# Giving back the high half of a weight slot apart from the whole slot in a two-block fp32 model

### What does this kernel compute?

```python
x = x + jnp.square(jax.nn.relu(h2 @ w_ff1[i] + b_ff1[i])) @ w_ff2[i] + b_ff2[i]    # first block, each of 2 layers
...
p = x @ w_in                                           # second block, even_mixer
...
h = jax.nn.gelu(jnp.einsum('md,mkd->mk', xb, exp_u[ib]).astype(F32), approximate=False)
coef = (gb * h).astype(xb.dtype)
return jnp.einsum('mk,mkd->md', coef, exp_v[ib])       # peer_ffn
```

### Which lines change?

A new semaphore `hi_used` is raised by the last product of a tile that reads `w_hi`. ScalarE's split waits for it and for the `lo_ready` of the slot's earlier tile, in place of `tile_used`. The splits of VectorE and GpSimd, which write `w_lo`, now wait for `tile_used` themselves.

```diff
             def mm2(dst, lh, ll, rh, first):
                 nc.tensor.matmul(dst, lh, rh, start=first, stop=False)
-                nc.tensor.matmul(dst, ll, rh, start=False, stop=False)
+                return nc.tensor.matmul(dst, ll, rh, start=False, stop=False)
...
-                                mm2(psum[2 * (c % 2) + t][:, :], hi[:, ki, ts], lo[:, ki, ts], w_hi[:, k % SPLIT, ws], ki == 0)
+                                by_hi = mm2(psum[2 * (c % 2) + t][:, :], hi[:, ki, ts], lo[:, ki, ts], w_hi[:, k % SPLIT, ws], ki == 0)
+                        if TT - 1 in group:
+                            by_hi.then_inc(hi_used, 1)
                         pe.wait_ge(lo_ready, base + (k + 1))
...
                 if free:
-                    act.wait_ge(tile_used, base + (k - 1))
+                    act.wait_ge(lo_ready, base + (k - 1))
+                    act.wait_ge(hi_used, base + (k - 1))
                 nc.scalar.activation(w_hi[:, k % SPLIT, :], raw[:, k % RAW, :], ACT.Copy).then_inc(hi_ready, 1)
...
                 dve.wait_ge(hi_ready, base + (k + 1))
+                if base + k >= SPLIT:
+                    dve.wait_ge(tile_used, base + (k - 1))
                 nc.vector.tensor_tensor(w_lo[:, k % SPLIT, :], raw[:, k % RAW, :], w_hi[:, k % SPLIT, :].bitcast(F32), ALU.subtract).then_inc(lo_ready, 1)
...
             pool.wait_ge(hi_ready, k + 1)
+            if before[k] is not None:
+                pool.wait_ge(tile_used, before[k] + 1)
...
                     done += 1
+                    if done == 2 * UNITS:
+                        ins.then_inc(hi_used, 1)
                     if done == 3 * UNITS:
                         ins.then_inc(tile_used, 1)
...
                 if before[k] is not None:
-                    act.wait_ge(tile_used, before[k] + 1)
+                    wait_lo(act, before[k])
+                    act.wait_ge(hi_used, before[k] + 1)
                 A.activation(hi_of(k), raw[:, k % RAW, :], ACT.Copy).then_inc(hi_ready, 1)
...
                 dve.wait_ge(hi_ready, k + 1)
+                if before[k] is not None:
+                    dve.wait_ge(tile_used, before[k] + 1)
                 V.tensor_tensor(lo_of(k), raw[:, k % RAW, :], hi_of(k).bitcast(F32), ALU.subtract).then_inc(lo_ready, 1)
```

More of the change, by code:

```diff
@@ L300, in __init__ @@
         self.lo_ready = sem("lo_ready")
+        self.hi_used = sem("hi_used")
         self.tile_used = sem("tile_used")
@@ L309, in first_block @@
     raw_loaded, hi_ready, lo_ready, tile_used, x_ready = m.raw_loaded, m.hi_ready, m.lo_ready, m.tile_used, m.x_ready
+    hi_used = m.hi_used
     def sb(name, shape, dt=F32, stack=ctx):
@@ L538, in featured @@
                         nc.tensor.matmul(dst, w_hi[:, k % SPLIT, ws], hi[:, ki, :], start=ki == 0 and f % 2 == 0, stop=False)
-                        nc.tensor.matmul(dst, w_hi[:, k % SPLIT, ws], lo[:, ki, :], start=False, stop=False)
+                        by_hi = nc.tensor.matmul(dst, w_hi[:, k % SPLIT, ws], lo[:, ki, :], start=False, stop=False)
+                    by_hi.then_inc(hi_used, 1)
                     pe.wait_ge(lo_ready, base + (k + 1))
@@ L1703, in natural @@
                             mm(dst, act_hi[:, ki, HALVES[t]], w_hi[:, k % SPLIT, ws], start=ki == 0, stop=False)
-                            mm(dst, act_lo[:, ki, HALVES[t]], w_hi[:, k % SPLIT, ws], start=False, stop=False)
+                            by_hi = mm(dst, act_lo[:, ki, HALVES[t]], w_hi[:, k % SPLIT, ws], start=False, stop=False)
+                    if TT - 1 in group:
+                        by_hi.then_inc(hi_used, 1)
                     wait_lo(pe, k)
@@ L1729, in featured @@
                         mm(dst, w_hi[:, k % SPLIT, ws], act_hi[:, ki, :], start=ki == 0 and f % 2 == 0, stop=False)
-                        mm(dst, w_hi[:, k % SPLIT, ws], act_lo[:, ki, :], start=False, stop=False)
+                        by_hi = mm(dst, w_hi[:, k % SPLIT, ws], act_lo[:, ki, :], start=False, stop=False)
+                by_hi.then_inc(hi_used, 1)
                 wait_lo(pe, k)
@@ L2032, in output @@
                         mm(psum[2 * t + c][:, :], c_hi[:, o % 2, cs], wh[:, ws], start=begin and jj == 0, stop=False)
-                        mm(psum[2 * t + c][:, :], c_lo[:, o % 2, cs], wh[:, ws], start=False, stop=False)
+                        by_hi = mm(psum[2 * t + c][:, :], c_lo[:, o % 2, cs], wh[:, ws], start=False, stop=False)
+                    if TT - 1 in group:
+                        by_hi.then_inc(hi_used, 1)
                     wait_lo(pe, k)
```

### What does the profiler show before the change?

The page is one execution under the profiler, slowest core; times in us unless marked ns, Lnnn a source line. Parts: engine busy times, 40 slices in busy tenths (PEclk is TensorE's granted clock), DMA queues, the critical chain, the costliest instruction groups (busy, mean ns, idle before and its releaser), DMA issues.

```text
span 3317.3 us, 49471 instructions
## 1 busy us (share of the span) xinstructions
PE 3220.0 (97%) x20642; PEld 2856.5 (86%) x20642; DVE 2162.5 (65%) x3111; ACT 1499.0 (45%) x1717; POOL 508.8 (15%) x278
## 2 busy tenths in 40 slices
PE   8999999999999999989999999999999999999998
PEld 8797889797977897877999989888769999989887
DVE  5765665577766555675987754555677977654555
ACT  6444454464434545612444444444344344444443
POOL 0000000000000000010776600000003766300000
PEclk9999999999999999999999999999999999999999
DMA  5454645444545454303444465555424444565553
GB/s 213 160 186 168 220 168 182 164 153 166 196 166 210 173 190 179 116 28 115 175 158 152 150 250 193 188 196 191 170 91 146 173 158 153 200 219 188 193 190 127
DMA packets 87657, 565.12 MB, mean 170 GB/s; under 512 B 10193, under 2 KB 10209, under 8 KB 23569
## 3 DMA queue, kind: packets, MB, share of 16 engines
q1 hardware_dynamic: 80496, 534.81, 44.9%
q0 software_dynamic: 6944, 27.21, 2.5%
HBM read 552.54 MB, written 9.44 MB: 169 GB/s over the span
## 4 chain that ended last, share of the span: by engine, by line
PE 45%; DVE 13%; ACT 2%; issue 1%; DVEq 0%; ACTq 0%
PE bank L2005 14%; PE bank L2033 7%; PE bank L2032 7%; PE bank L2037 7%; PE bank L1986 3%; DVE hid L2736 1%; DVE hid L2773 1%; DVE hid L2754 1%; PE bank L1729 1%; PE bank L1730 1%; PE bank L1703 1%; PE bank L1709 1%; PE bank L1704 1%; PE bank L1737 1%; DVE topi L2733 1%
## 5 line engine op out<-in xcount | busy, mean ns | idle before, releaser
L2161 ACT ACTIVATE w_hi<-raw 128x2048 fp32r<-128x2048 f32 x291 | 557.6, 1916 | 762.9 <-PE bank L2037 376.9
L2438 DVE TENSOR_TENSOR w_lo<-raw,w_hi 128x2048 fp32r<-128x2048 f32 x222 | 508.7, 2292 | 555.7 <-ACT w_hi L2161 554.8
L987 DVE TENSOR_TENSOR w_lo<-raw,w_hi 128x2048 fp32r<-128x2048 f32 x200 | 458.1, 2292 | 345.5 <-ACT w_hi L748 343.6
L748 ACT ACTIVATE w_hi<-raw 128x2048 fp32r<-128x2048 f32 x201 | 384.7, 1916 | 464.6 <-PE bank L521 314.5
L2005 PE MATMUL bank<-act_hi,w_hi 128*128 128x256 f32 x2048 | 507.7, 287 | 0.0
L2005 PE MATMUL bank<-act_lo,w_hi 128*128 128x256 f32 x2048 | 503.2, 284 | 0.0
L2033 PE MATMUL bank<-w_hi,c_lo 128*128 128x512 f32 x1024 | 398.7, 389 | 0.0
L2032 PE MATMUL bank<-w_hi,c_hi 128*128 128x512 f32 x1024 | 398.7, 389 | 0.0
L2005 PEld LDWEIGHTS bank<-act_lo,w_hi 128*128 128x128 f32 x2048 | 392.3, 192 | 0.1
L2005 PEld LDWEIGHTS bank<-act_hi,w_hi 128*128 128x128 f32 x2048 | 392.3, 192 | 0.1
L1626 POOL TENSOR_TENSOR w_lo<-raw,w_hi 128x2048 fp32r<-128x2048 f32 x70 | 337.4, 4827 | 345.0 <-ACT w_hi L2161 181.7
(11 more groups left out here) (507 smaller groups left out, 5325.0 us busy)
## 6 DMA issues: line engine op xcount, KB each, us to landing
raw<-weights SPq DMA_DIRECT2D x492, 1024.0 KB, 4.8
row<-rows POOLq DMA_DIRECT2D x48, 256.0 KB, 4.3
spill<-staged SPq DMA_DIRECT2D x32, 256.0 KB, 2.8
hid<-spill SPq DMA_DIRECT2D x32, 256.0 KB, 4.8
y<-w_pe POOLq DMA_DIRECT2D x2, 1024.0 KB, 5.0
ln_row_mix<-ln_rows POOLq DMA_DIRECT2D x4, 512.0 KB, 4.9
hid<-keys POOLq DMA_DIRECT2D x2, 1024.0 KB, 6.2
ln_row_ffn<-ln_rows POOLq DMA_DIRECT2D x4, 512.0 KB, 8.0
```

The costliest lines, as they stand in the source:

```text
L748: nc.scalar.activation(w_hi[:, k % SPLIT, :], raw[:, k % RAW, :], ACT.Copy).then_inc(hi_ready, 1)
L987: nc.vector.tensor_tensor(w_lo[:, k % SPLIT, :], raw[:, k % RAW, :], w_hi[:, k % SPLIT, :].bitcast(F32), ALU.subtract).then_inc(lo_ready, 1)
L2161: A.activation(hi_of(k), raw[:, k % RAW, :], ACT.Copy).then_inc(hi_ready, 1)
L2438: V.tensor_tensor(lo_of(k), raw[:, k % RAW, :], hi_of(k).bitcast(F32), ALU.subtract).then_inc(lo_ready, 1)
```

### How long did it take before?

| | us |
|---|---|
| median of 3 runs | 3315.24 (3314.55 to 3317.05) |
| the profiled execution | 3319.13 |
| its span | 3317.3 |
| PE busy | 3220.0 (97%) |
| DVE busy | 2162.5 (65%) |
| ACT busy | 1499.0 (45%) |
| POOL busy | 508.8 (15%) |
| mean busy share of the DMA engines on queue 1 | 44.9% |

### What happened to the run time?

The edit hardly moved the run time (-0.16%).

The changed kernel takes 3309.06 us (median of 20 runs, 3306.66 to 3315.16) where the kernel before takes 3315.77 us beside it (20 runs, 3311.38 to 3320.78). The ratio is 0.9984, with a 95% interval of 0.9978 to 0.9991: 3 to 7 us faster.

What follows compares the result with a forecast made beforehand. TensorE was taken as the bound, busy 3220.0 of 3317.3 us, leaving at most about 97 us to win. Gains of 6 us (second block) and 5 us (first block) sum to 11 us: 3304 us, 8 times in 10 between 3295 and 3312 us.

Steps and rivals of the forecast that it cites:

- The mechanism of the gain: Splits queued ahead of work TensorE waits for: the copy runs during the low products, each link losing up to 1.9 us.
- 5 us for the first block: First block: waits behind norms and head norms are 16.9 and 10.6 us, much of it unrelated to splits; 5 us counted.
- 6 us for the second: Second block: a copy at eight places on the chain of waits, at most 15 us, capped by TensorE's waits; 6 us counted.
- The step that failed is the one on the expert layers: Expert layers, called most of the span: TensorE never waits for a weight half, so copies about 2 us earlier gain nothing.
- Every instruction may start no later than before: Whole kernel: no instruction is to start later than before the change, except for the added semaphore waits.
- The strongest way to a slower kernel: 492 signals and some 900 waits cost TensorE 0.02 us a tile, 10 us; with contention 3323 us; slower by over 0.2%: 0.04.
- The contention that the forecast put beside it: Serial stretches: contention between copies and subtractions, added to the price of signals and waits, giving 3323 us.

### Why the direction and the range held and the expert layers were misjudged

The time forecast was 3304 us, 11 us below the kernel before; measured were 3309.06 us, 3 to 7 us below the kernel beside it. The direction and the range held. The main cause of the outcome is that two effects of the early copies largely cancelled, and the forecast knew only the first: a gain of some 17 to 19 us outside the selection of the experts, and a loss of some 11 to 13 us inside it. The gain is the step from 3315.5 to 3296.2 us (early release everywhere but in the tiles of the selection), or from 3326.1 us (only there) to 3309.1 us (everywhere). The loss is the step from 3315.5 to 3326.1 us, or from 3296.2 to 3309.1 us. The 95% intervals are wider: 11 to 22 us for the gain and 9 to 18 us for the loss, each against the kernel before. That the time came out near the forecast is in part luck: without the loss it would have been 3296.2 us, near the lower end of the range (3295 us).

**The mechanism of the gain was right, its size probably too small.** The forecast said that a copy of 1.9 us leaves the path wherever a split stands in the queue ahead of work that TensorE waits for. With the early release everywhere but in the selection's tiles the kernel took 3296.2 us against 3315.5 us (ratio 0.9934 to 0.9967), and with the signals but no early release at all it took 0.9997 (0.9988 to 1.0007) of the time before. So the gain is the early copies' and not the signals'. In the changed kernel one of the eight copies on the chain of waits was left. The forecast counted 5 us for the first block and 6 us for the second. In the kernel that took 3296.2 us TensorE's waits in the first block, up to 1308 us, fell from 43.3 to 39.7 us (head norms 10.6 to 5.9 us), 3.6 us and not 5. Those of the second block outside the selection fell from 38.6 to 28.5 us, 10 us and not 6: this is the term that was mis-sized. The gain in time is some 5 us more than the 13.8 us by which all waits fell there (85.4 to 71.6 us). Part of that rest is the granted clock, which falls behind some waits, but single traces of kernels with nearly the same waits differ by several microseconds: the trace with signals only is 6.5 us shorter than that of before, with medians that the runs cannot tell apart. How much of the gain is clock stays open. The gain itself shows in every trace: the first selection began at 1574.8 to 1578.5 us in the three without early release ahead of it, and at 1562.6 to 1566.5 us in the three with it.

One reading of the forecast was wrong without touching its sum: the expert layers are not most of the span but 47% of it (1579 to about 2350 us, and from 2529 us to the end).

**The step that failed is the one on the expert layers, "There the change moves ScalarE's copy and VectorE's subtraction about 2 us forward into more slack, and gains nothing", together with "Every instruction may start no later than before".** The forecast looked at TensorE in the steady part of the layer and found slack, which is right there: in no trace does it wait for a half of a weight tile. But during the first 24 tiles of each expert layer the limit is VectorE's selection of the experts, and GpSimd makes the low halves beside it. VectorE's instructions start no later only if each takes as long as before, and here the length depends on what GpSimd does at that moment. The early copies moved GpSimd's subtractions 1.9 us forward against VectorE's chain of selection (its instructions from the first MAX8 to the last product into `sel`). The chain grew from 141.2 to 145.3 us in both layers, and TensorE's wait for it from 1.8 to 5.9 us each. Behind the longer wait the granted clock was 0.50 from 1711 to 1715 us (1.2 of 2.4 GHz), and the next 32 products took 5.20 instead of 3.91 us. From the first low product of the tile ahead of the wait to the first low product of the tile behind it TensorE took 14.33 us instead of 8.39 in the first expert layer and 13.90 instead of 8.38 in the second: 11.5 us lost in the two traces, in line with the loss in time.

The runs show this cause from both sides. With the early release only in the 23 tiles per layer whose low half GpSimd makes during the selection, the kernel was slower than before, 3326.1 us against 3315.5 us, with a chain of 145.3 us. With it everywhere else the chain was 141.2 us, although it began 15.8 us earlier and the new waits of VectorE and GpSimd were in place. GpSimd's subtraction that begins 37.55 us behind the start of the chain in the kernel before begins 37.55 us behind it there too, and 35.65 us behind it with the early release in those 23 tiles alone. With GpSimd's subtractions cut to a sixteenth (20 tiles per layer, part of the low halves left out) VectorE's work up to its last reduction took 120.8 us instead of 143.9, every long instruction was short, TensorE did not wait for the selection, and the time was 3293.8 us in one run.

Which instructions are held can be read in the trace: those of VectorE that read two operands from SBUF (`hid<-hid,topf` 5.86 us instead of 2.29, `best<-best,gsum` 4.65 instead of 0.29, the sums `hid<-tops` 17.6 us in all instead of 6.5), a short copy (1.43 instead of 0.17) and, in the kernel before, a cast. `hid<-posf,bank`, whose second operand is in PSUM, and the reductions of the same size took 2.29 us throughout. The Trainium skill, page "SBUF — State Buffer", section "Who interferes with whom", says that VectorE and GpSimd share a pair of ports under an exclusive lock, that an instruction of VectorE with two SBUF inputs contends with one of GpSimd that reads SBUF, and that one with at most one SBUF input outside its two-port modes does not contend. The trace agrees: the hold of `best<-best,gsum` ended 0.15 us after GpSimd's subtractions did, and `hid<-posf,bank` took 2.29 us each time. Whether the short copy and the cast ran in such a mode no run here shows.

**The strongest way to a slower kernel was the wrong one.** The forecast priced the 492 signals at 0.02 us each, 10 us in all, a price that no row of a trace gave. With signals and waits alone the ratio was 0.9997 (0.9988 to 1.0007). The contention that the forecast put beside it was between ScalarE's copies and VectorE's subtractions; the one that came was between GpSimd and VectorE. That its cost is near those 10 us is chance.

### What carries over to other kernels?

Releasing a buffer earlier shifts every engine that is fed from it, also one that had slack. Where such an engine holds another one's instructions, as GpSimd does VectorE's, look for the stage whose chain runs on the held engine and compare the length of that chain in both traces; an "earlier is never later" argument needs durations that stay the same. Where the stages differ, give the early release only to those that gain: here that is worth 3296 us instead of 3309 us, by one condition.

### What did the runs show of the hardware beyond the expectation?

- GpSimd's subtraction of a 128 x 2048 tile (4.62 us alone) can hold an instruction of VectorE for many times its own length (4.65 us instead of 0.29): with those subtractions cut short the selection up to its last reduction shrank from 143.9 to 120.8 us, so about 23 us of it, a sixth, was holding.
- GpSimd is held as well: a subtraction that began inside VectorE's `hid<-hid,topf` took 5.51 us instead of 4.62 us.
- The phase repeats. In both expert layers the chain was 141.2 us before, with the signals alone and with the early release outside the selection, and 145.3 us after and with the early release in the selection alone: ten chains in five traces, each group alike to 0.1 us. A difference of 4 us of this kind is not noise.
